# A decoder layer: the residual gate's row sums spread over the attention steps, mask products three units earlier

### What is the reference?

```python
mod = silu(c) @ w_ada + b_ada
shift, scale, gate = split(mod, 3)
h = rmsnorm(x, norm_gain) * (1 + scale) + shift
(u_a, z_a, q, k, v, z_b, q_idx, k_idx, w_idx, g_a, g_b) = split(h @ w_in)
y_a = multiscale_pool(u_a) * silu(z_a)
q, k = rope(rmsnorm(q)), rope(rmsnorm(k))
score = sum_h(w_idx * relu(q_idx @ k_idx))     # causal
idx = top_k(score, 256)                        # per query; ties go to the lower key
y_b = attention(q, k[idx], v[idx]) * silu(z_b)
merged = sigmoid(g_a) * (y_a @ w_branch_a) + sigmoid(g_b) * (y_b @ w_branch_b)
out = x + gate * (merged @ w_out)
```

### Which lines change?

Four things are altered. The mask products and their copies go behind the units 5 to 10 of `ga` in place of 8 to 13. The square roots of the last query tiles are issued ahead of the first `zb` tile, where they stood behind the fourth. The sixteen gate pieces of 256 KB, loaded into three buffers ahead of the attention loop, become eight of 512 KB in one buffer, the first loaded ahead of the loop and each next one two steps after the sum that frees the buffer. And the sums move from ahead of the loop to the steps 4, 8, ..., 32 in it, two rows of multiplications at each.

```diff
-    MASK_UNIT = {8 + n: FREE_BLOCKS + n for n in range(NSEL)}
+    MASK_UNIT = {5 + n: FREE_BLOCKS + n for n in range(NSEL)}
+    GATE_STEP = {4 * n + 4: n for n in range(8)}
     GATE_ROWS = {18: 0, 34: 1}
...
-            gate_w = alloc(s, "gate_w", [P, 3, HALF])
+            gate_w = alloc(s, "gate_w", [P, 2, HALF])
...
 # ScalarE
+            for t in NORM_LATE:
+                query_root(t)
             for i in range(2):
                 for t in range(NT):
                     zb_tile(i, t)
-                    if (i, t) == (0, 3):
-                        for late in NORM_LATE:
-                            query_root(late)
...
-            def load_gate(n):
-                g, k = n // KD, n % KD
-                if n >= 3:
-                    act.wait_ge(gate_used, n - 2)
-                act.dma_start(gate_w[:, n % 3, :], w_ada.rearrange("(p k) n -> p k n", k=KD)[
-                    :, k, 2 * D + g * HALF:2 * D + (g + 1) * HALF]).then_inc(gate_in[n % 3], 16)
-            GATE_LOADS = {13: range(0, 3), 15: range(3, 8)}
...
-                    if 4 * i + u == 15:
-                        act.wait_ge(bias_ready, NSEL + 1)
-                        act.dma_start(gate[0:1, :], b_ada[:, 2 * D:3 * D]).then_inc(gate_row_in, 16)
-                    for n in GATE_LOADS.get(4 * i + u, []):
-                        load_gate(n)
...
             branch_a_copy(0)
-            for n in range(8, 11):
-                load_gate(n)
...
+            def load_gate(n):
+                g, j = n // 4, n % 4
+                if n:
+                    act.wait_ge(gate_used, n)
+                act.dma_start(gate_w[:], w_ada.rearrange("(p k) n -> p k n", k=KD)[
+                    :, 2 * j:2 * j + 2, 2 * D + g * HALF:2 * D + (g + 1) * HALF]).then_inc(gate_in, 16)
...
             load_sga(3)
+            act.wait_ge(bias_ready, NSEL + 1)
+            act.dma_start(gate[0:1, :], b_ada[:, 2 * D:3 * D]).then_inc(gate_row_in, 16)
+            load_gate(0)
             q_split_hi(0)
             for n in range(1, WA_FIRST):
                 branch_a_copy(n)
-                for g in {1: range(11, 14), 2: range(14, 16)}.get(n, []):
-                    load_gate(g)
...
             for i in range(HEADS + 6):
...
+                if i - 2 in GATE_STEP and GATE_STEP[i - 2] + 1 < 8:
+                    load_gate(GATE_STEP[i - 2] + 1)
...
 # VectorE
+            dve.wait_ge(pp_full, PP_HT)
             def gate_add(n):
-                g, k = n // KD, n % KD
+                g, j = n // 4, n % 4
                 acc = gate_acc[:, g * HALF:(g + 1) * HALF]
-                c = c_silu[:, k:k + 1]
-                dve.wait_ge(gate_in[n % 3], 16 * (n // 3 + 1))
-                if k == 0:
-                    v.tensor_scalar(acc, gate_w[:, n % 3, :], c, None, ALU.mult).then_inc(gate_used, 1)
-                else:
-                    v.scalar_tensor_tensor(acc, gate_w[:, n % 3, :], c, acc, ALU.mult, ALU.add).then_inc(gate_used, 1)
-                dve.drain()
+                dve.wait_ge(gate_in, 16 * (n + 1))
+                for u in range(2):
+                    c = c_silu[:, 2 * j + u:2 * j + u + 1]
+                    if j == 0 and u == 0:
+                        ins = v.tensor_scalar(acc, gate_w[:, u, :], c, None, ALU.mult)
+                    else:
+                        ins = v.scalar_tensor_tensor(acc, gate_w[:, u, :], c, acc, ALU.mult, ALU.add)
...
+                ins.then_inc(gate_used, 1)
...
-            for n in range(2 * KD):
-                gate_add(n)
-            dve.wait_ge(pp_full, PP_HT)
             for i in range(HEADS + 6):
...
                                            neg_max[:, i % 2:i % 2 + 1]).then_inc(logit_done, 1)
...
+                if i in GATE_STEP:
+                    gate_add(GATE_STEP[i])
```

More of the change, by code:

```diff
@@ L347, in tenants_c @@
             alloc(s, "zone_s", [P, 8 * 256])
-            gate_w = alloc(s, "gate_w", [P, 3, HALF])
-            alloc(s, "below_rel", [P, 64])
+            gate_w = alloc(s, "gate_w", [P, 2, HALF])
+            alloc(s, "below_rel", [P, 9 * 64])
             with ExitStack() as k:
@@ L409, in hybrid_layer @@
         stk_hi, stk_lo = sem("stk_hi"), sem("stk_lo")
-        gate_sum, gate_used, gate_row_in = sem("gate_sum"), sem("gate_used"), sem("gate_row_in")
-        gate_in = [sem(f"gate_in{i}") for i in range(3)]
+        gate_sum, gate_in, gate_used, gate_row_in = sem("gate_sum"), sem("gate_in"), sem("gate_used"), sem("gate_row_in")
         eq_ready, bias_ready = sem("eq_ready"), sem("bias_ready")
@@ L1888, in _ @@
                     mask_end(b - 1)
+            dve.wait_ge(pp_full, PP_HT)
             def gate_add(n):
-                g, k = n // KD, n % KD
+                g, j = n // 4, n % 4
                 acc = gate_acc[:, g * HALF:(g + 1) * HALF]
-                c = c_silu[:, k:k + 1]
-                dve.wait_ge(gate_in[n % 3], 16 * (n // 3 + 1))
-                if k == 0:
-                    v.tensor_scalar(acc, gate_w[:, n % 3, :], c, None, ALU.mult).then_inc(gate_used, 1)
-                else:
-                    v.scalar_tensor_tensor(acc, gate_w[:, n % 3, :], c, acc, ALU.mult, ALU.add).then_inc(gate_used, 1)
-                dve.drain()
-                if k == KD - 1:
+                dve.wait_ge(gate_in, 16 * (n + 1))
[5 more added lines that the diff above has]
+                        ins = v.scalar_tensor_tensor(acc, gate_w[:, u, :], c, acc, ALU.mult, ALU.add)
+                    if u == 0:
+                        dve.drain()
+                ins.then_inc(gate_used, 1)
+                if j == 3:
                     dve.wait_ge(gate_row_in, 16)
+                    dve.drain()
                     own = gate_acc[0:1, g * HALF:(g + 1) * HALF]
```

### Where does the old version spend its time?

How to read it: one execution, slowest core, us unless ns; L and a number is a source line. 1 busy time by engine, 2 the same in 40 slices (tenths; PEclk the granted TensorE clock), 3 DMA queues, 4 the chain that set the end, 5 groups by cost and what they waited for, 6 DMA issues and landing times.

```text
span 881.5 us, 14124 instructions
## 1 busy us (share of the span) xinstructions
PE 820.9 (93%) x5038; PEld 721.7 (82%) x5042; DVE 617.7 (70%) x1275; ACT 342.3 (39%) x615; POOL 324.6 (37%) x288
## 2 busy tenths in 40 slices
PE   3899999999999999999995996799999999999998
PEld 3699998889988888878884774588888887889998
DVE  5846449978988888988887454567777885663442
ACT  6463456664122222223411211366667773330000
POOL 1024623525325778626522001644424000891110
PEclk9899999999999999999997998699999999999999
DMA  9830110013312312211222036433221103753332
GB/s 359 335 96 2 48 49 25 25 48 121 120 49 95 96 48 96 96 48 48 84 96 71 37 120 199 172 119 98 96 73 49 37 1 96 243 187 120 120 97 72
DMA packets 62686, 87.96 MB, mean 100 GB/s; under 512 B 5881, under 2 KB 44317, under 8 KB 61726
## 3 DMA queue, kind: packets, MB, share of 16 engines
q10 hardware_dynamic: 28226, 41.96, 14.5%
q1 hardware_dynamic: 32476, 38.86, 14.0%
q0 software_dynamic: 1920, 6.29, 1.9%
HBM read 66.12 MB, written 20.97 MB: 99 GB/s over the span
## 4 chain that ended last, share of the span: by engine, by line
PE 51%; DVE 32%; issue 5%; DMA 3%; ACT 3%; DVEq 3%; SPq 1%; POOL 1%; ACTq 1%; POOLq 0%
DVE junk L1784 20%; PE pp L551 12%; PE pp L552 11%; PE pp L553 11%; PE ps L689 3%; PE pp L861 3%; PE ps L688 3%; PE pt L844 3%; DVE accept L1796 3%; DVE cand L1798 2%; DMA ada_w<-in_w_ada 2%; PE pt L872 1%; DVE pT L1847 1%; DMA gate_w<-in_w_ada 1%; DVEq L1801 1%
## 5 line engine op out<-in xcount | busy, mean ns | idle before, releaser
L494 POOL TENSOR_TENSOR w_lo<-w_raw,w_hi 128x1024 fp32r<-128x1024 f32 x50 | 122.8, 2474 | 243.5 <-ACT w_hi L489 192.7
L1784 DVE TENSOR_SCALAR_CACHE_REDUCE junk<-score,cand 128x384 uint8<-128x384 f32 (+1 forms) x186 | 168.6, 944 | 19.3 <-issue 13.3
L551 PE MATMUL pp<-hT_hi,w_hi 128*128 128x512 f32 x384 | 151.3, 394 | 0.0
L553 PE MATMUL pp<-hT_hi,w_lo 128*128 128x512 f32 x384 | 150.2, 391 | 0.0
L552 PE MATMUL pp<-hT_lo,w_hi 128*128 128x512 f32 x384 | 150.2, 391 | 0.0
L551 PE MATMUL pp<-w_hi,hT_hi 128*128 128x256 f32 x352 | 101.2, 287 | 0.5 <-ACT zb_out L1038 0.5
L553 PE MATMUL pp<-w_hi,hT_lo 128*128 128x256 f32 x352 | 99.4, 282 | 0.0
L552 PE MATMUL pp<-w_lo,hT_hi 128*128 128x256 f32 x352 | 99.4, 282 | 0.0
L551 PEld LDWEIGHTS pp<-hT_hi,w_hi 128*128 128x128 f32 x384 | 72.7, 189 | 16.2 <-issue 0.8
L553 PEld LDWEIGHTS pp<-hT_hi,w_lo 128*128 128x128 f32 x384 | 72.5, 189 | 15.3
L552 PEld LDWEIGHTS pp<-hT_lo,w_hi 128*128 128x128 f32 x384 | 72.6, 189 | 14.9
(11 more groups left out here) (269 smaller groups left out, 1833.7 us busy)
## 6 DMA issues: line engine op xcount, KB each, us to landing
w_raw<-in_w_in SPq DMA_DIRECT2D x36, 512.0 KB, 3.8
ada_w<-in_w_ada SPq DMA_DIRECT2D x7, 1024.0 KB, 11.6
sgb_spill<-stage ACTq DMA_DIRECT2D x16, 256.0 KB, 2.0
sga_spill<-stage ACTq DMA_DIRECT2D x16, 256.0 KB, 2.0
stage<-sga_spill ACTq DMA_DIRECT2D x16, 256.0 KB, 3.0
gate_w<-in_w_ada ACTq DMA_DIRECT2D x16, 256.0 KB, 3.8
ma_spill<-stage POOLq DMA_DIRECT2D x16, 256.0 KB, 2.4
w_raw<-in_w_out SPq DMA_DIRECT2D x8, 512.0 KB, 4.0
```

The costliest lines, as they stand in the source:

```text
L494: nc.gpsimd.tensor_tensor(lo, raw, hi.bitcast(F32), ALU.subtract).then_inc(w_lo_done, 1)
L551: nc.tensor.matmul(o, a_hi, b_hi, start=first, stop=False)
L553: return nc.tensor.matmul(o, a_lo, b_hi, start=False, stop=last)
L1784: v.tensor_scalar(junk[:, n % 2, 0:keys(b)], score[:, score_at(b):score_at(b + 1)], least, None, ALU.is_ge, ALU.add, accum_out=cnt[:, n:n ...
```

### How fast was the old version?

| | before |
|---|---|
| median of three runs | 883.28 us |
| the profiled execution's own time | 883.28 us |
| its span in the profile | 881.5 us |
| mean granted TensorE clock | 0.977 |
| busy: TensorE / VectorE / ScalarE / GpSimd | 93% / 70% / 39% / 37% of the span |
| chain that ended last: TensorE / VectorE | 51% / 32% |

### What was predicted before the run?

VectorE's bisection was taken to bound the kernel up to the masks. From 883.3 us, 3.5 off for sooner first logits, 1 off for a steadier loop start and 4 added for sums in the loop gave 882.8 us, range 875 to 892.

### What happened to the run time?

Change in run time: +1.3%.

The changed kernel takes 896.79 us (median of four runs, 894.95 to 898.21) against 884.62 us for the kernel before in the same runs: a ratio of 1.0131, with a 95% interval of 1.0083 to 1.0178. It is 12 us slower; the range given was 875 to 892.

What follows compares the result with a forecast made beforehand.

Steps and rivals of the forecast that it cites:

- the bisection as the bound ahead of the masks: Up to the masks VectorE's bisection bounds; early square roots free a 1.16 us wait, ending it about 1.2 us sooner.
- the stretch of `ga`: From the masks to the end of `ga`: three more units, 16.3 us, follow the bisection, 66.5 us in place of 50.2.
- the first logits: Behind `ga`, without gate loads and sums in the way, first logits come at about 561, 3.5 us sooner.
- a steadier start of the loop: At the start of the attention loop, a steadier TensorE should save about 1 us.
- The step that failed: In the loop, eight gate sums of about 1.6 us, 13 us of VectorE, lose only a third, 4 us.
- The strongest way to a slower end: In the loop, each sum stalls the chain in full with about 1 us load wait: 21 us lost, near 900.

### Why was the prediction wrong?

The prediction was "no change", 882.8 us; the kernel became 1.3% slower, 896.79 us against 884.62.

**The main cause.** The mask products stand three units of `ga` earlier, so three units of TensorE's work that had run under VectorE's bisection now run behind it: TensorE stands idle for 11.94 us ahead of the masks with three units more still to do, and the last unit of `ga` is out 13.3 us later than before. With the masks alone put back, TensorE came to them without a wait and the kernel took 883.62 us, a ratio of 0.9979 (0.9950 to 1.0008) to the kernel before. With the loads and sums put back and the masks left moved, it took 896.62 us, as the changed kernel does. So the masks' move costs the 12 us, and the sums' move, which should have paid for it, pays nothing. It trades a stretch ahead of the loop for an equally long one in it. (No run undoes the early square roots alone, so what they are worth is not shown.)

**Right: the bisection as the bound ahead of the masks.** The early square roots take VectorE's wait of 1.16 us away; TensorE loses 9.55 us at the first `zb` tiles, where about 8 were forecast, and has 11.94 us to wait for the bisection afterwards. That loss is not on the path. The masks were forecast 1.2 us sooner and came 2.5 us sooner; counted from the last work that is the same in both kernels, the sums of squares of the last query tiles, 4.3 us. Why the rest came is not known.

**Right: the stretch of `ga`.** Forecast were 66.5 us from the first mask transposes to the eviction of unit 15; it took 66.0 (479.26 to 545.26), against 50.2 before.

**Right in direction, by luck to the microsecond: the first logits.** They were forecast for 561, 3.5 us sooner than before, and came at 561.02. But unit 15 was out 1.7 us sooner than forecast and the stretch behind it took 15.8 us in place of 14, and the execution that was profiled was 1.8 us late ahead of all that was changed; counted from there, the first logits came 5.3 us sooner.

**Missed, small: a steadier start of the loop, worth 1 us.** It did not come: by the logits of step 4 the changed kernel is 1.3 us behind in the loop (7.48 us from its first logits against 6.14). TensorE has eight products to do there, 2.86 us, that it had done ahead of the first logits before the change.

**The step that failed: of 13 us of sums in the loop a third was taken as lost, 4 us.** 17.55 us were lost: from the first logits to those of step 36 the loop takes 95.56 us in place of 78.01, and 16.2 of the 17.55 come from the step of the first sum on. Two things were wrong in that term.

First, next to none of VectorE's idle time could be used. It stands at 25.2 us before and 25.6 after, though VectorE does 17.15 us more. The loop is a chain that passes VectorE several times a step, and its idle time there is waiting for ScalarE and TensorE. A sum that makes VectorE late makes TensorE late (11.3 us of new waits for the reduction that frees its PSUM bank, the memory for its results), and VectorE then waits for the two as long as ever (for ScalarE's copies of the probabilities 13.2 us before, 11.6 after). TensorE's granted clock was lower behind that idle time: after 4 us in which it was busy for 0.06, it was granted 0.62 of 2.4 GHz on average over the next 4, part of them at its lower level of 1.2. The same 473 products of the loop kept it busy for 81.55 us at 0.92, and for 75.68 us at 0.98 in the kernel whose sums were begun while TensorE was still in `ga`. The runs bear out that the loop grows with VectorE's time on the sums: with 0, 11.1, 18.4 and 22.5 us of sums in the loop (sums begun under `ga`, cut to 8 of 512 columns, as changed, and placed behind the reduction) it takes 80.4, 88.1, 95.6 and 101.9 us. One run is off this line: with each sum one step later, 14.9 us of sums cost as much, 96.3 us, with 2.5 us of waits for their loads. These two tries to find a better place inside the loop, one step later and behind the reduction, came to 899.91 and 904.15 us.

Second, the sums are longer than two rows of 0.75 us each. VectorE spends 18.4 us on them, not 13: some multiplications run beside GpSimd and take up to 3.44 us. The trace of the kernel before had this already, in the tile view of its sums (shortest, middle and longest in ns); the forecast went by one row, of two multiplications that met no such work:

```profile
L1898 DVE SCALAR_TENSOR_TENSOR gate_acc<-gate_w,c_silu,gate_acc x14: 750/752/3127, 530.2 to 560.7; 128x512 f32<-128x512 f32 x14
```

With 8 columns in place of 512 the longest still took 2.92 us where others took 0.225, beside 2.37 and 0.72 us of GpSimd work. The Trainium skill, "SBUF — State Buffer", section "SBUF: two separate sides", states that VectorE and GpSimd share a port pair as an exclusive lock, held for a whole instruction, and that a VectorE operation with two inputs in SBUF takes part in this against a GpSimd operation that reads SBUF. The trace agrees that the one that comes later waits, and here it waited for two instructions in a row: the 8 columns began 0.17 us behind GpSimd's first and ended with its second (594.11 and 594.07). It is not the whole loss: with no multiplication over 1.7 us, one step later, the loop took 96.3 us.

The sum of the prediction was 883.3 - 3.5 - 1 + 4. With the measured terms, counted from the last work that is the same in both kernels, the change is -5.3 + 17.55, or 12.3 us, and the medians lie 12.2 apart. The strongest way to a slower end, as the prediction named it, was that each sum stalls the chain in full (21 us lost, near 900). That is close to what happened, with a stretch by GpSimd in the place of the load waits it assumed (0.8 us in all).

### What carries over to other kernels?

The idle time of an in-order engine inside a loop whose chain passes through it in every step is not room for more work: count what is added there nearly in full (here each us of sums made the loop 0.7 to 1.2 us longer than the 78.0 and 80.4 us it took without them), unless a row shows that the next step does not wait for it. Room is where an engine waits for a long block of another's work: the same sums, begun while TensorE is still in `ga`, leave the loop nearly as it was, and the kernel takes 885.38 us in place of 896.79. And work that one engine does under another's long phase is free only there; moving the point where the two meet three units ahead cost 12 us of the 16.3 that three units take.

### What was not expected of the hardware?

A VectorE multiplication of 8 columns took 2.92 us beside two GpSimd instructions of 2.37 and 0.72 us, against 0.225 us for most others: it ended with the second of them, not with the one it met. Sixteen steps later another took 1.96 us and again ended with the second.
